# Two 1024x1024 projections of a fused three-layer block, multiplied as split halves instead of as plain f32

**Profile.** One profiled execution on the slowest core, in us unless ns is written; L12 is line 12 of the kernel. 1 busy time (PEld: TensorE's weight loads), 2 busy tenths in 40 slices (PEclk: granted clock), 3 DMA queues, 4 the chain that ended last, 5 costly groups with the idle time before them and its releaser, 6 DMA issues.

```text
span 1782.3 us, 20684 instructions
## 1 busy us (share of the span) xinstructions
PE 1627.6 (91%) x8543; PEld 1354.0 (76%) x8543; DVE 828.0 (46%) x1329; ACT 494.6 (28%) x772; POOL 486.1 (27%) x198
## 2 busy tenths in 40 slices
PE   5989889899999898988988999998999988979997
PEld 5877667659999787757765999887888866569996
DVE  2889531414333498933232423437940233146344
ACT  2110331304444111042141444311001222054443
POOL 0000000008888000000001988700000000049885
PEclk9999888899999999987989999999999999989999
DMA  5543323146666554422324666646554511346663
GB/s 135 141 128 95 97 72 95 47 131 181 188 187 177 120 140 111 110 78 71 95 59 143 186 184 189 171 128 191 154 154 130 165 42 41 106 129 190 184 192 122
DMA packets 331581, 234.25 MB, mean 131 GB/s; under 512 B 20134, under 2 KB 315457, under 8 KB 331488
## 3 DMA queue, kind: packets, MB, share of 16 engines
q1 hardware_dynamic: 331488, 232.94, 46.0%
HBM read 231.82 MB, written 1.09 MB: 131 GB/s over the span
## 4 chain that ended last, share of the span: by engine, by line
PE 77%; DVE 14%; ACT 4%; DMA 2%; SPq 2%; issue 1%; POOL 1%; DVEq 0%; POOLq 0%; ACTq 0%
PE ps L1769 18%; PE ps L939 13%; PE ps L573 12%; DVE WK L1418 6%; PE ps L1752 3%; PE ps L1753 3%; PE ps L1754 3%; PE ps L2061 3%; PE ps L961 2%; DVE WK L1559 2%; PE ps L923 2%; PE ps L922 2%; PE ps L924 2%; PE ps L1794 2%; PE ps L561 1%; PE ps L1063 1%
## 5 line engine op out<-in xcount | busy, mean ns | idle before, releaser
L1159 POOL TENSOR_TENSOR w_lo<-raw,w_hi 128x1024 fp32r<-128x1024 f32 x128 | 319.9, 2518 | 833.7 <-ACT w_hi L1193 833.3
L1769 PE MATMUL ps<-hN,raw 128*128 128x256 f32 (+1 forms) x1376 | 314.8, 390 | 4.7 <-DMA raw<-in_w_in_dram 4.7
L1769 PEld LDWEIGHTS ps<-hN,raw 128*128 128x128 f32 (+1 forms) x1376 | 266.5, 195 | 53.0 <-issue 9.2
L630 POOL TENSOR_TENSOR w_lo<-raw,w_hi 128x1024 fp32r<-128x1024 f32 x66 | 166.0, 2539 | 446.3 <-ACT w_hi L652 446.1
L939 PE MATMUL ps<-hN,raw 128*128 128x256 f32 x896 | 196.2, 381 | 6.7 <-DMA raw<-in_w_in_dram 6.7
L1193 ACT ACTIVATE w_hi<-raw 128x1024 fp32r<-128x1024 f32 x128 | 135.7, 1060 | 223.1 <-DMA raw<-in_w_ff_dram 103.5
L939 PEld LDWEIGHTS ps<-hN,raw 128*128 128x128 f32 x896 | 171.0, 191 | 30.7 <-DMA raw<-in_w_in_dram 7.1
L1752 PE MATMUL ps<-h_hi,w_hi 128*128 128x256 f32 x512 | 143.4, 280 | 1.2 <-DVE h_lo L1421 1.2
L1753 PE MATMUL ps<-h_lo,w_hi 128*128 128x256 f32 x512 | 143.2, 280 | 0.0
L1754 PE MATMUL ps<-h_hi,w_lo 128*128 128x256 f32 x512 | 142.8, 279 | 0.0
L1418 DVE TENSOR_TENSOR fr<-fr 128x512 f32<-128x512 f32 x32 | 25.3, 790 | 211.3 <-ACT fr L1201 211.3
(11 more groups left out here) (276 smaller groups left out, 2417.1 us busy)
## 6 DMA issues: line engine op xcount, KB each, us to landing
raw<-in_w_in_dram SPq DMA_DIRECT2D x160, 512.0 KB, 3.8
raw<-in_w_ff_dram SPq DMA_DIRECT2D x128, 512.0 KB, 4.1
raw<-in_w_ffn_in_dram SPq DMA_DIRECT2D x44, 512.0 KB, 4.0
raw<-in_w_ffn_out_dram SPq DMA_DIRECT2D x22, 512.0 KB, 3.7
raw<-in_w_out_dram SPq DMA_DIRECT2D x16, 512.0 KB, 3.7
raw<-in_w_br_s_dram SPq DMA_DIRECT2D x8, 512.0 KB, 3.5
raw<-in_w_br_gla_dram SPq DMA_DIRECT2D x8, 512.0 KB, 3.4
raw<-in_w_br_mla_dram SPq DMA_DIRECT2D x8, 512.0 KB, 3.5
```

The costliest lines, as they stand in the source:

```text
L630: nc.gpsimd.tensor_tensor(out=w_lo[i % RING][:, 0:kt * n], in0=raw[i % RING][:, 0:kt * n], in1=w_hi[i % RING][:, 0:kt * n], op=ALU.subtrac ...
L1159: nc.gpsimd.tensor_tensor(out=w_lo[i % RING][:, 0:kt * n], in0=raw[i % RING][:, 0:kt * n], in1=w_hi[i % RING][:, 0:kt * n], op=ALU.subtract)\
L1769: last = MM(out, w[:, k, c0:c0 + n], x[:, x0 + k, :], start=k == 0, stop=k == kt - 1)
```

**Timings so far.**

| what | value |
|---|---|
| time, median of 3 | 1787.69 us (1787.11 to 1789.47) |
| the profiled execution's own time | 1784.05 us |
| its span in the profile | 1782.3 us |
| TensorE matmuls (PE) busy | 1627.6 us (91%) |
| VectorE (DVE) busy | 828.0 us (46%) |
| ScalarE (ACT) busy | 494.6 us (28%) |
| GpSimd (POOL) busy | 486.1 us (27%) |
| mean granted TensorE clock | 0.951 of full |
| plain f32 product of `w_out`, both layers | 128 records, 55.4 us busy, 593 ns each |
| plain f32 product of `w_mix_out` | 64 records, 30.7 us busy, 644 ns each |

**Reference program.**

```python
# first block, two layers
merged = (g[:, :, 0] * (o_a @ w_br_mla[l])
          + g[:, :, 1] * (o_b @ w_br_gla[l])
          + g[:, :, 2] * (o_c @ w_br_s5[l]))
x = x + merged @ w_out[l]
h2 = rms_norm(x, norm2_g[l])
x = x + jnp.square(jax.nn.relu(h2 @ w_ff1[l])) @ w_ff2[l]
...
# second block, one layer
merged = jax.nn.sigmoid(z_ga) * y_attn + jax.nn.sigmoid(z_gc) * y_conv
x = x + rms_norm_2(merged @ w_mix_out[l], g_post_mix[l])
h = rms_norm_2(x, g_pre_ffn[l])
x = x + rms_norm_2(swiglu_ffn(h, w_ffn_in[l], w_ffn_out[l]), g_post_ffn[l])
```

**Change tried.**

`w_out` and `w_mix_out` join the split weights. The merged activation is split too: ScalarE copies each piece to `h_hi`, VectorE subtracts it to `h_lo`, in the four pieces of the sum. TensorE runs 96 fp32r matmuls of 512 columns for each projection, where 64 records of plain f32 stood. On ScalarE the copies of the first three slabs of the projection stand ahead of the split of the activation.

```diff
-SPLIT = ("w_ff1", "w_ff2", "w_ffn_in", "w_ffn_out")
+SPLIT = ("w_out", "w_ff1", "w_ff2", "w_mix_out", "w_ffn_in", "w_ffn_out")
...
+        def merged_hi(act, A_, l, at, src):
+            for p in range(NP):
+                act.wait_ge(hf_ok.s, hf_ok(l, at + p + 1))
+                A_(piece(h_hi, p), piece(src, p), ACT.Copy).then_inc(mh_ok.s, 1)
+
+        def merged_lo(dve, tt, l, src, p):
+            dve.wait_ge(mh_ok.s, mh_ok(l, p + 1))
+            tt(piece(h_lo, p), piece(src, p), piece(h_hi, p), ALU.subtract).then_inc(ml_ok.s, 1)
+
+        def merge_sum(dve, tt, l, g, other):
+            for p in range(NP):
+                tt(piece(g, p), piece(g, p), piece(other, p), ALU.add).then_inc(hf_ok.s, 1)
+                if p:
+                    merged_lo(dve, tt, l, g, p - 1)
+            merged_lo(dve, tt, l, g, NP - 1)
+
         def down(MM, l, w, f, k, first_k, last_k):
+            by_rows(MM, l, w, f_hi[f], f_lo[f], k, first_k, last_k)
+
+        def by_rows(MM, l, w, f_h, f_l, k, first_k, last_k):
             wh, wl = (x[:, 0, :] for x in w)
             for b in range(NT):
                 tb = slice(P * b, P * b + P)
-                for x, y, n in ((f_hi[f], wh, 0), (f_hi[f], wl, 1), (f_lo[f], wh, 2)):
+                for x, y, n in ((f_h, wh, 0), (f_h, wl, 1), (f_l, wh, 2)):
                     for h in range(2):
                         last = MM(ps_tok(2 * b + h), x[:, k, tb], y[:, 512 * h:512 * h + 512],
...
             take_pair(3)
+            prep(J_MO + RING)
+            merged_hi(act, A_, L, NP * 2, G2)
+            for k in range(KD - RING):
+                prep(J_MO + RING + k + 1)
             prep(J_FF + 1)
...
-            for p in range(NP):
-                tt(piece(g, p), piece(g, p), piece(gc, p), ALU.add).then_inc(hf_ok.s, 1)
+            merge_sum(dve, tt, L, g, gc)
...
             for k in range(KD):
-                w, _ = weights(J_MO + k)
+                w = weights(J_MO + k)
                 if k % 2 == 0:
-                    pe.wait_ge(hf_ok.s, hf_ok(L, NP * 2 + k // 2 + 1))
-                for i in range(4):
-                    last = MM(ps_tok(i), G2[:, k, P * (i // 2):P * (i // 2) + P], w[:, 0, 512 * (i % 2):512 * (i % 2) + 512],
-                              start=k == 0, stop=k == KD - 1)
-                    if k == KD - 1 and i < 3:
-                        last.then_inc(tm_out.s, 1)
-                last.then_inc(used.s, 1)
+                    pe.wait_ge(ml_ok.s, ml_ok(L, k // 2 + 1))
+                by_rows(MM, L, w, h_hi, h_lo, k, k == 0, k == KD - 1)
```

More of the change, by code:

```diff
@@ L347, in build @@
         tm_out = sig("tm_out", 6)
+        mh_ok = sig("mh_ok", NP)
+        ml_ok = sig("ml_ok", NP)
         hf_ok = sig("hf_ok", 2 * NP)
@@ L1381, in _ @@
                 act.preload_act_table_set("natural_log_exp_and_others")
+                prep(I_OUT + RING)
+                merged_hi(act, A_, l, NP, G)
+                for k in range(KD - RING):
+                    prep(I_OUT + RING + k + 1)
                 prep(I_FF + 1)
@@ L1610, in merge @@
                     if k == 0:
-                        for p in range(NP):
-                            tt(piece(g, p), piece(g, p), G[:, KD + 2 * p:KD + 2 * p + 2, :], ALU.add)\
-                                .then_inc(hf_ok.s, 1)
+                        merge_sum(dve, tt, l, g, G[:, KD:2 * KD, :])
                 link(V.memset(WK[:, 2560:3584], 0.0))
@@ L2056, in _ @@
                 for k in range(KD):
-                    w, _ = weights(l, I_OUT + k)
+                    w = weights(l, I_OUT + k)
                     if k % 2 == 0:
[L2059 to L2065, removed]
+                        pe.wait_ge(ml_ok.s, ml_ok(l, k // 2 + 1))
+                    by_rows(MM, l, w, h_hi, h_lo, k, k == 0, k == KD - 1)
                 x_to_h(pe, MM, l, 1)
```

**Forecast.** The prediction took TensorE to bound the projections. Product gain 19.2 us, less 11 for later starts, 1.5 at the ends and 2.5 for the clock, gave about 4.2 us gained: 1783.5 us, range 1777 to 1791.

**After the run.** About level: a run takes 0.42% more time than it did.

The changed kernel takes 1793.23 us (median of 15 executions) against 1787.69 us: slower, ratio 1.0042 (95% interval 1.0027 to 1.0057), about 7.5 us (4.8 to 10.2). The ratio is taken over all executions; the two medians lie 5.5 us apart. Its profiled execution took 1789.56 us, the fastest of the 15 (up to 1803.07 us), with a span of 1787.5 us, 5.2 us above the span before.

The account below looks back on a forecast made before the run.

Parts of the forecast that it names:

- What bounds the stage: In the projections: TensorE bounds them, and GpSimd's 2.6 us a slab just keeps up with TensorE's 12 x 0.22 us.
- The gain of the product: In each projection: 96 new matmuls take about 21.3 us, gaining 6.4 us per projection and 19.2 us in three.
- The later start: Before each projection's first matmul: copying three slabs and splitting piece 0 delay it by 3.7 us, 11 us in all.
- GpSimd's hold of VectorE: Before each projection: GpSimd forms the third slab's remainder while VectorE works, delaying the first matmul up to 2 us more.
- The chain: Before each projection: third slab's load (about 4 us) and copy (1.06 us), then piece 0's split; start slips by 3 us.
- The clock: In the two first-block layers: longer TensorE idle may lower the granted clock, counted as 2.5 us lost.
- The second block: Its projection, 30.7 us before, was counted with the same 6.4 us gain as each of the three projections.
- The end of the stage: At each projection's end: both halves of the second token block finish together, costing 0.5 us each, 1.5 us in all.
- The forecast's own way to be slower: VectorE held each time, both layers starting at half clock, GpSimd late in the slabs: about 1793 us; slower by over 0.2%: 0.15.

**Why the prediction was wrong.**

The forecast was 4.2 us gained (1783.5 us, range 1777 to 1791); measured were about 7.5 us lost. The main cause: in the two layers of the first block the projection starts 4.72 and 4.49 us later than before, and its product is only 3.40 and 3.34 us shorter. With these two projections alone split, the kernel took 1796.24 us against 1789.11 us (ratio 1.0036), while with the second block's alone, and started early, it took 1782.22 us (0.9955). Below, a stage is the stretch from VectorE's gating of the last branch to the first feed-forward matmul.

- **What bounds the stage** was read rightly. TensorE's product and the wait for its first operand make up most of the stage; GpSimd keeps up with the slabs (2.39 us for one, one every 2.80 us). With added matmuls that put the first layer's start at 13.35 us after the gating instead of 7.89, the stages grew by 14.4 us in sum, and the time by 13.7 us in the medians (8 us by the ratios to the kernel before).
- **The gain of the product**, put at 6.4 us each, was mis-sized. The forecast took 0.22 us for 512 columns out of 135 matmuls of two sizes in 20 us, with two of 256 columns to each of 512. The stretch held 96 of 256 columns and 39 of 512, which gives 0.23 us. The trace has two such matmuls in 0.467 us, so 96 take 22.4 us at full clock, where the forecast had 21.3; with TensorE kept busy ahead of them, the product took 22.74 us, a gain of 4.96 us and 1.4 us less than forecast. The Trainium skill, "TensorE: Matmul & The Clock Gate", section "Wait — 56ns, not 53.3ns?", gives 215.7 ns from start to start of matmuls of 512 columns at full clock. By that figure the 96 would take an estimated 20.7 us; the trace disagrees for these fp32r matmuls, with 233 ns.
- **The later start**, put at 3.7 us each, had the right mechanism and too small a size: 4.72, 4.49 and 5.40 us, 14.6 us in all against 11. The forecast was 3 us for a chain (load and copy of the third slab, then the split of the first piece) and 0.7 us, out of up to 2, for GpSimd's hold of VectorE. The chain was sized rightly: with GpSimd's second and third remainder put behind the first piece, so that none held VectorE, the start came 2.8 to 3.0 us later than before the change. The hold was not: it cost the other 1.93, 1.53 and 2.42 us. It came in every projection: the first `h_lo` took 2.42 us instead of 0.68 in the first block, and two adds took 5.48 us instead of 1.29 in the second. Taking away a part of the lateness took away the slowdown: with the third slab's copy moved behind the pieces the starts came 5.8 us after the gating and the time was level with before (ratio 0.9999), and with the late remainders it was 1.0001.
- **The clock** was named, with 2.5 us for the first block. Behind 8.00 and 7.75 us of idle both its projections began mostly at half clock, where before they ran at full clock; that cost 1.56 and 1.62 us (24.30 and 24.37 against 22.74 and 22.76 us with no idle), 3.2 us in all. It also limits what an early start can give: with 4.65 us of idle the first block's product still took 25.06 us, and its stages 37.1 us against 36.4, no gain at all. The first layer's norm took 0.84 us more, at a lowered clock too, which the forecast did not count. With TensorE kept busy ahead of the projection its matmuls still took 5.47 us (3.84 before), so another cause is behind this, which stays open.
- **The second block** was treated as one of three equal cases, and it is not. Its plain product was already at half clock for 6 us before the change (30.67 us against 27.70), so there the split took away 6.25 us and lost nothing to the clock that was not lost before. That this is near the forecast 6.4 us is luck: the forecast set 21.3 us against 27.7, measured were 24.42 against 30.67, and the two misses of 3 us cancel. With 0.94 us less idle ahead of the norm, this is why the stage got shorter by 1.66 us even with a start 5.40 us later, and by 5.0 us with an early one.
- **The end of the stage**, 0.5 us each: 0.68 us more idle ahead of the norm in each layer of the first block, right in size; in the second block 0.94 us less.

In sum the stages lose 3.0 us where the forecast gained 4.2. The starts cost 3.6 us more than forecast; the products, with the clock, gave 13.0 us where 16.7 were forecast; the norms, which the forecast left out, cost 1.0 us; the ends cost 1.1 us less. So the steps that failed are two terms of the sum: GpSimd's hold of VectorE, taken as 0.7 us and measured as 1.5 to 2.4, and the split product, taken as 21.3 us with 2.5 us of clock loss in all, and measured as 22.7 us at full clock and 24.3 to 24.4 us at the clock it got.

The forecast's own way to be slower (VectorE held each time, both layers of the first block starting at half clock, GpSimd behind late in the slabs) gave 1793 us, above the upper end of its range. The first two came true and the third did not, so it named the right causes, and that its time was hit so closely is in part luck.

The measured 7.5 us (4.8 to 10.2) is more than the stages show. The 2.2 us of the profiles outside the stages stay open, and so do some 6 us by which the kernel with both edits to the start (the pieces split ahead of the third slab's copy, the remainders behind the first piece; 1792.39 us, ratio 1.0016) fell short of its stages. Those stretches vary between executions with TensorE's clock. Ahead of the first layer's gating the same 1482 matmul records took 366.81 us in one profile, with TensorE busy for 312.76 us at a mean granted clock of 0.93, and 372.96 us in another, with 319.81 us at 0.91; the other six lie between. That the split makes them longer on average is not shown; with one block split alone the time followed the stages to within 3 us.

**What to carry to other kernels.**

Splitting an operand on other engines puts a chain ahead of the first matmul: price that chain, and the operations that the same engines must do first in their own order, against the shortening of this one stage, and not against the share of TensorE in the whole. Look at whether the stage ran at full clock before: the split with an early start gained 5.0 us where the plain product already began at half clock, and nothing where it did not. Take the distance between matmuls from a stretch of one shape, or count the shapes before dividing.

**What the runs showed of the hardware that was not expected.**

- The clock at the start is not a matter of the idle alone. Behind 3.27 us of idle the plain product began at 1.00 in both layers of the first block and at 0.51 in the second. Behind 4.65 us the clock was still at 1.00 in the idle, and 0.62 over the 4.5 us of matmuls that followed. What sets which it will be was not tried.
- Two GpSimd subtractions, one after the other, held back a VectorE addition for 2 us each in the second block (5.48 us for two additions that take 1.29 us alone), and took 5.09 us themselves, where one alone takes 2.34: they hardly slowed down.
